# First chunk of a two-model kernel: its weights in two pieces, its high halves in front of the squares, its sums behind it

**Profile.** One profiled execution on the slowest core, in us unless ns is written; L12 is line 12 of the kernel. 1 busy time (PEld: TensorE's weight loads), 2 busy tenths in 40 slices (PEclk: granted clock), 3 DMA queues, 4 the chain that ended last, 5 costly groups with the idle time before them and its releaser, 6 DMA issues.

```text
span 3207.9 us, 36434 instructions
## 1 busy us (share of the span) xinstructions
PE 3145.3 (98%) x14951; PEld 2552.3 (80%) x14951; DVE 1984.2 (62%) x2667; ACT 1225.0 (38%) x1644; POOL 590.6 (18%) x461
## 2 busy tenths in 40 slices
PE   9999999999999999999999989999999999999998
PEld 6877788888887777888878866777888888878886
DVE  6555657666665556677656567765555589963433
ACT  4234442233432334422244355643433353442222
POOL 1000000000100010799961000002333000010000
PEclk9999999999999999999999999999999999999999
DMA  3222233454222222455432000022332422222221
GB/s 125 82 92 79 83 147 136 166 198 176 96 82 89 79 99 100 145 184 199 168 109 89 29 26 27 15 99 105 122 128 105 151 79 106 98 98 94 94 104 66
DMA packets 55621, 342.40 MB, mean 107 GB/s; under 512 B 5984, under 2 KB 7840, under 8 KB 18208
## 3 DMA queue, kind: packets, MB, share of 16 engines
q1 hardware_dynamic: 54080, 337.46, 29.1%
q10 hardware_dynamic: 1376, 2.62, 0.2%
HBM read 327.47 MB, written 12.58 MB: 106 GB/s over the span
## 4 chain that ended last, share of the span: by engine, by line
PE 75%; POOL 10%; DVE 9%; ACT 3%; issue 2%; DMA 0%; DVEq 0%; ACTq 0%; POOLq 0%
PE PS L264 74%; POOL FA L273 10%; DVE FA L281 1%; DVE wl L273 1%; ACT PB L270 1%; PE PS L267 1%; DVE UL L273 1%; DVE SC L273 1%; DVE PB L273 1%; DVE PS L273 1%; DVE SC L281 1%; ACT UH L270 1%; DVE UL L281 0%; ACT FA L270 0%; ACT SC L270 0%
## 5 line engine op out<-in xcount | busy, mean ns | idle before, releaser
L264 PE MATMUL PS<-UH,wh 128*128 128x512 f32 (+1 forms) x2104 | 831.1, 395 | 8.0 <-DVE wl L273 4.0
L264 PE MATMUL PS<-UH,wl 128*128 128x512 f32 (+1 forms) x2104 | 817.5, 389 | 0.0
L264 PE MATMUL PS<-UL,wh 128*128 128x512 f32 (+1 forms) x2104 | 816.9, 388 | 0.0
L273 DVE TENSOR_TENSOR wl<-raw,wh 128x2048 fp32r<-128x2048 f32 (+2 forms) x255 | 560.6, 2200 | 398.4 <-ACT wh L270 398.3
L264 PE MATMUL PS<-RH,wh 128*128 128x512 f32 (+2 forms) x1640 | 646.7, 394 | 7.1 <-DVE FA L281 3.2
L264 PE MATMUL PS<-RH,wl 128*128 128x512 f32 (+2 forms) x1640 | 640.1, 390 | 0.0
L264 PE MATMUL PS<-RL,wh 128*128 128x512 f32 (+2 forms) x1640 | 639.7, 390 | 0.0
L270 ACT ACTIVATE wh<-raw 128x2048 fp32r<-128x2048 f32 (+2 forms) x255 | 452.7, 1780 | 237.0 <-DMA raw<-in_wall 170.2
L264 PEld LDWEIGHTS PS<-UH,wh 128*128 128x128 f32 x2104 | 395.7, 188 | 114.0 <-issue 18.1
L264 PEld LDWEIGHTS PS<-UL,wh 128*128 128x128 f32 x2104 | 396.1, 188 | 82.5 <-issue 3.8
L264 PEld LDWEIGHTS PS<-UH,wl 128*128 128x128 f32 x2104 | 395.7, 188 | 82.6
(11 more groups left out here) (215 smaller groups left out, 3170.8 us busy)
## 6 DMA issues: line engine op xcount, KB each, us to landing
raw<-in_wall SPq DMA_DIRECT2D x224, 1024.0 KB, 4.8
FA<-in_wmod SPq DMA_DIRECT2D x48, 1024.0 KB, 4.8
raw<-in_wall SPq DMA_DIRECT2D x29, 512.0 KB, 3.5
kspec<-FA SPq DMA_DIRECT2D x8, 1024.0 KB, 7.0
FA<-kspec SPq DMA_DIRECT2D x8, 1024.0 KB, 6.8
PB<-in_window SPq DMA_DIRECT2D x16, 256.0 KB, 4.6
Hs<-in_xT ACTq DMA_DIRECT2D x4, 512.0 KB, 8.1
FA<-in_w SPq DMA_DIRECT2D x4, 512.0 KB, 5.7
```

Of the source, the lines that this page charges most:

```text
L264: return self.put(self.eng and self.eng.matmul(out, w, x, start=start, stop=stop, skip_group_check=True))
L273: return self.put(self.eng and self.eng.tensor_tensor(out, a, b, op))
```

**Timings so far.**

- median of 3 runs: 3210.53 us (3208.97 to 3211.22)
- the profiled execution: 3209.67 us
- its span, first to last instruction: 3207.9 us
- PE busy: 3145.3 us, 98% of the span
- DVE busy: 1984.2 us, 62%
- ACT busy: 1225.0 us, 38%
- POOL busy: 590.6 us, 18%
- mean granted TensorE clock: 0.993 of full speed
- first chunk's products on PE: 12.98 to 25.6 us
- first small head sums of PE: 48.20 us

**Reference program.**

```python
def rms_norm(x, g):
    xf = x.astype(jnp.float32)
    y = xf * lax.rsqrt(jnp.mean(xf * xf, axis=-1, keepdims=True) + EPS)
    return (y * g.astype(jnp.float32)).astype(x.dtype)
...
    for i in range(DEPTH):
        u = rms_norm(h, norm_mix_g[i])
        proj = u @ w_in[i]
        ...
        q1 = rms_norm(q[..., 0, :], q_norm_g[i])
        ...
        lam = (jnp.exp(jnp.sum(lam_q1[i].astype(jnp.float32) * lam_k1[i].astype(jnp.float32)))
               - jnp.exp(jnp.sum(lam_q2[i].astype(jnp.float32) * lam_k2[i].astype(jnp.float32)))
               + lam_init)
```

**Patch.** The first chunk's load is issued in two pieces of 512 KB, and ACT and DVE halve each piece by itself: the first piece ahead of the x tiles, the second behind tile 1. ACT makes all eight high halves of x ahead of all eight squares. DVE makes the lambdas' element products behind the low halves and no longer waits for the constants ahead of them. In PE's program the idle products are 13 in one run; the lambdas' small products stand behind the first chunk; the first chunk waits for the first piece's low half ahead of tile 0 and for the second's ahead of tile 4; the square sums go from behind the first chunk to behind the third tile of the second, and the spread from there to behind its sixth tile. PE's `layer` with its line 773 is as it was.

```diff
@@ -622,14 +622,17 @@
 
         def first_x(tag, keys, frees, n):
 
-            p.wait_ge("w_lo", tag)
+            if n:
+                p.wait_ge("w_lo", tag)
             if n in SHIFTED:
                 shift_products(tag, n)
             for key, fr in zip(keys, frees):
                 take(key, *fr)
-            if n == 0:
-                p.wait_ge("ld_con", 0)
             for k in range(8):
+                if n == 0 and k == 0:
+                    p.wait_ge("w0_lo", 0)
+                elif n == 0 and k == 4:
+                    p.wait_ge("w_lo", tag)
                 for e in x_made(n, k, True):
                     p.wait_ge(*e)
                 for m, key in enumerate(keys):
@@ -643,7 +646,8 @@
                 elif n and k == 5:
                     spread(n)
             if n == 0:
-                square_sums(0)
+                p.wait_ge("ld_con", 0)
+                lambdas()
 
         def second_x(tag, keys, frees, n):
 
@@ -658,6 +662,8 @@
                 if k < 7:
                     p.then_inc("early", (n, k))
                 if n == 0 and k == 2:
+                    square_sums(0)
+                if n == 0 and k == 5:
                     spread(0)
 
         def shift_products(tag, n):
@@ -1321,9 +1327,7 @@
                     group(key, ps(key), [(pair(("ho", j), 256 * k + 128 * m), R(k), [("ym_lo", k)]) for k in range(8)])
 
         p.wait_ge("idle", 0)
-        idle(10)
-        lambdas()
-        idle(7)
+        idle(13)
         for l in range(2):
             layer(l)
         second_attention()
@@ -1371,6 +1375,10 @@
             a.wait_ge(*h_made(n, k))
             if n in LATE or (n in TWICE and (n != 3 or k < 4)):
                 early_hi(n, k)
+            square(n, k)
+
+        def square(n, k):
+
             if k == 0:
                 if n in (2, 5):
                     a.wait_ge("r_x", (n // 3, 3, 7))
@@ -1963,9 +1971,18 @@
             a.dma_start(Hs[:, 2 * k:2 * k + 2, :], xv[:, 2 * k:2 * k + 2, :]).then_inc("ld_x%d" % k, 0, 16)
             if k == 0:
                 a.dma_start(CO[:, :], aps["consts"]).then_inc("ld_con", 0, 16)
-        w_hi(("qk", 0, 0), 0)
+        a.wait_ge("raw_0", 0)
+        first = whole(("qk", 0, 0)), pair(("qk", 0, 0), 0, 2048)[0]
+        a.activation(first[1][:, 0:1024], first[0][:, 0:1024], ACT.Copy).then_inc("w0_hi", 0)
         for k in range(8):
-            stream(0, k)
+            a.wait_ge(*h_made(0, k))
+            early_hi(0, k)
+            if k == 1:
+                a.wait_ge("raw0", ("qk", 0, 0))
+                a.activation(first[1][:, 1024:2048], first[0][:, 1024:2048], ACT.Copy).then_inc("w_hi", ("qk", 0, 0))
+                done[0] += 1
+        for k in range(8):
+            square(0, k)
         for l in range(2):
             a.wait_ge("sum", ("lam", l))
             x = XS[:, 16 + 6 * l:22 + 6 * l]
@@ -2813,14 +2830,19 @@
 
         v.memset(RL[:, 7, :].bitcast(F32), 1.0).then_inc("idle", 0)
         v.memset(SC[:, :, 0:16], 0.0)
+        whole0, (high, low) = whole(("qk", 0, 0)), pair(("qk", 0, 0), 0, 2048)
+        v.wait_ge("w0_hi", 0)
+        v.tensor_tensor(low[:, 0:1024], whole0[:, 0:1024], high[:, 0:1024].bitcast(F32), SUB).then_inc("w0_lo", 0)
         v.wait_ge("ld_par", 0)
-        v.wait_ge("ld_con", 0)
+        for k in range(8):
+            early_low(0, k)
+            if k == 1:
+                v.wait_ge("w_hi", ("qk", 0, 0))
+                v.tensor_tensor(low[:, 1024:2048], whole0[:, 1024:2048], high[:, 1024:2048].bitcast(F32), SUB).then_inc("w_lo", ("qk", 0, 0))
+                done[0] += 1
         for l in range(2):
             q, k = at[("lam_q1", l)], at[("lam_k1", l)]
             v.tensor_tensor(XS[:, 16 + 6 * l:18 + 6 * l], PR[:, q:q + 2], PR[:, k:k + 2], MUL).then_inc("lam_z", l)
-        w_lo(("qk", 0, 0), 0)
-        for k in range(8):
-            early_low(0, k)
         for l in range(2):
             layer(l)
         w_lo(("kv",), 2)
@@ -2978,8 +3000,12 @@
                     s.wait_ge("w_lo", before[0])
                 else:
                     s.wait_ge(*before[5])
-            s.dma_start(whole(tag), wall[offset[r]:offset[r] + p * n].rearrange("(p n) -> p n", p=p)).then_inc(
-                "raw%d" % (r % RAWS), tag, 16)
+            src = wall[offset[r]:offset[r] + p * n].rearrange("(p n) -> p n", p=p)
+            if r == 0:
+                s.dma_start(whole(tag)[:, 0:1024], src[:, 0:1024]).then_inc("raw_0", 0, 16)
+                s.dma_start(whole(tag)[:, 1024:2048], src[:, 1024:2048]).then_inc("raw0", tag, 16)
+                return
+            s.dma_start(whole(tag), src).then_inc("raw%d" % (r % RAWS), tag, 16)
 
         def modulation(l, i):
             if i >= 2:
```

**Effect.** Change in run time: +0.34%.

The changed kernel takes 3221.98 us (median of 7 runs) against 3209.1 for the kernel before in the same runs: the ratio is 1.0034, its 95% interval 1.0024 to 1.0044. One of the seven runs took 4520.32 us at a mean granted clock of 0.649 and is left out of the ratio; the other six took 3215.89 to 3222.58 us, 3221.0 in the median. The ratio makes the change some 11 us slower, 8 to 14 by the interval; forecast were 9.2, and 3219.7 us with a range from 3214.0 to 3224.5. The profiled execution has a span of 3220.2 us, 12.3 more than before. 10.3 of them are there by PE's first head sums; the rest of the kernel takes 3161.7 us against 3159.7.

What follows compares the result with a forecast made beforehand. It took the chain through PE and DVE's copy of the spread roots as the bound. Copy delay 6.0 plus two clock losses of 1.6 gave 9.2 us, added to the 3210.53 median: 3219.7 us, range 3214.0 to 3224.5.

Steps and rivals of the forecast that it cites:

- the copy of the roots: DVE's copy of the spread roots, at 32.61 us before: forecast 6.0 us later without clock loss, near 42 with it.
- First product: PE's start of the first chunk: 11.4 us instead of 12.98, 1.6 us sooner, set by the second weight half on DVE.
- Pace: First chunk: low halves at 0.74 us, PE bound, 10.9 us to 22.3; 3.3 us won up to its end.
- Second chunk's weights: Between first and second chunk: halving waits behind the exponentials, PE idle 5.2 us, second chunk at 27.5 against 27.32.
- Sums and spread: Within the second chunk: sums and three more tiles precede the copy, 11.1 us after chunk start instead of 5.29.
- Clock: After PE's gaps ahead of the first and second chunks: half clock costs 1.6 us each, bounds 0 and 3.2 each.
- long low stretches: Rival: clock stays low twice as long after a gap, or the third chunk brings another stretch; some 13 us, 3223.5, chance 0.12.
- Adds of POOL: Adds before ACT's squares: last square at 22.3 (pace 1.33 us) or 24.1 (1.70); slower adds 1.4 us only without clock loss.
- Full pass to the end: From DVE's copy to PE's head sums: each microsecond of delay arrives at the head sums, forecast at 57 instead of 48.20.
- 6.0 + 1.6 + 1.6: The forecast's sum up to the head sums: 6.0 us later copy plus two clock losses of 1.6, 9.2 us in all.

Runs made afterwards that it cites:

- exponentials behind the half: Changed kernel with ACT's high half of chunk 1 ahead of the two exponentials instead of behind them: 3215.37 us, 1.0019 to the kernel before.
- the kernel with 3155.7: Changed kernel without PE's wait for chunk 0's whole low half at the head of its layer: 3216.52 us, 1.0019 to the kernel before.
- the five with 3160.3 to 3161.0: Changed kernel with gaps filled (3215.4 us), sums and spread put back (3213.9), ACT's half first (3215.37), or all mended plus earlier chunk 2 half (3212.46); before, ACT reordered (3213.95).
- the two with 3163.6: Kernel before with 45 more idle products ahead of the first chunk: 3220.69 us; changed kernel with all priced steps mended: 3209.88 us.
- the order of ACT alone: Kernel before with only ACT's eight high halves of x moved ahead of the eight squares: 3213.95 us, 1.0010 to the kernel before.

**Why the prediction was right.**

It named the copy of the roots as the number that counts, and each step of its sum shows in the trace; of the clock's term the cause was right, the size was not.

- *First product*: 11.4 forecast, 11.32 measured, set by the second half of the weights behind two low halves. Without line 773's wait it is 9.39. The gap ahead of it was 4.25 us for the 3.95 forecast, as the idle products ended at 7.08 and not at 7.45.
- *Pace*: low halves of 0.74 us were forecast for DVE without POOL beside it; six took 4.06 us. PE doesn't wait between the tiles of the first chunk.
- *Second chunk's weights*: 5.2 us without work forecast, 4.89 measured. With the exponentials behind the half, chunk 2 starts 3.0 us sooner.
- *Sums and spread*: 5.8 us forecast. Put back, they give 6.65 together with a cheaper low stretch; in the kernel with exponentials behind the half, without a low stretch on chunk 2, the way from its start to the copy was 11.2 us against the 11.1 of the sum.
- *Clock*: this term was too small. Twice 1.6 were forecast, 2.7 and 2.0 measured; with the gaps filled, 4.6 went. Both stretches lasted 6.8 us, as the rival "long low stretches" had it, but each began before the products that it hit, by 1.3 and 2.7 us. That twice 1.6 came as near as it did is luck in part: the forecast had stretches half as long that lie on products wholly. The measured 3221.98 us stand between the forecast's 3219.7 and that rival's 3223.5, and the time alone would not part the two.
- *Adds of POOL*: 1.33 us from add to add forecast for adds that run alone, 1.43 measured (8.55 for six), 1.68 before beside DVE. The rule of the Trainium skill ("SBUF — State Buffer", "Who interferes with whom"), by which only the overlap slows them, is the nearer of the two paces (the last square was over at 22.8 instead of 22.3). It hid, as the sum said, since the exponentials were released at 25.2 only.
- *Full pass to the end*: head sums at 58.48 for the 57 forecast; delaying PE alone by 9.0 us cost 9.9.

So 6.0 + 1.6 + 1.6 was 5.6 + 2.7 + 2.0 = 10.3. The other 2.0 us of the profiled executions lie behind the head sums, where the change touches nothing. Behind the head sums the clock was at half for 27.3 us before the change and for 34.1 after it, leaving out the last 30 us (worked out from its mean in rows of 1 us). The 6.8 us more, at half the pace, are 3.4 us of work by estimate, against 2.0 to be explained. Of the stretches that make the difference, take two: PE's wait for the same low half, 1.8 us near 1654 before and 2.0 us near 1664 after, was followed by the full clock in the one and by a low stretch in the other; a second stretch, near 2850, has none to answer it before, though the eight other kernels all have one there. First the changed kernel's stretches, then the other's:

```profile
1665.00:1668.00 3.00, 2.49 (x6) 0.58 1.08 411
2850.00:2852.00 2.00, 2.00 (x6) 0.50 0.00 0
```

```profile
1656.00:1660.00 4.00, 4.00 (x19) 1.00 1.03 414
2838.00:2842.00 4.00, 4.00 (x22) 1.00 0.24 33
```

Over all kernels of the table that rest of the span goes from 3155.7 to 3163.6 us without any order in the delay, but roughly in the order of the time at half clock: 17.1 us of it in the kernel with 3155.7, 30.7 in the five with 3160.3 to 3161.0, 34.1 and 37.5 in the two with 3163.6. That the change brought these two stretches, and that they would come in each execution, was not shown.

**What to carry to other kernels.**

To start the first products sooner is worth only what reaches the next thing that the chain waits for; follow the gain through each engine's written order to that point, and look above all at small instructions that keep their place there while what they wait for is moved behind other work. A wait at the head of a function can undo a finer wait inside it. An engine that stands still ahead of real work pays twice where its clock follows its activity, so what is moved out of a gap should leave something in it.

**What the runs showed of the hardware.**

Two gaps of PE of 2.0 us (without the wait at the head, and near 2130 in the kernel before) were followed by low stretches of 3.4 us, those of 4.3 and 4.4 us in the changed kernel by 6.8 us each, although products stood back to back from 11.32 and 29.79 on; the 1.4 us gap of the kernel with the exponentials behind the half was followed by none. The length of the gap alone doesn't give that of the stretch: with the order of ACT alone, waits of 1.1 and 1.2 us, with only the small products of the square sums between them, came with a low stretch of 6.8 us, from 26.4 to 33.2. DVE's halves of 128 x 2048 elements and POOL's adds of 128 x 512 hold each other up: an add took 1.3 us without one (1.43 from add to add), 2.9 us beside one such half, and three took 7.58 us beside two, while the second half took 2.75 instead of 2.29. The first ten idle products took 4.63 us although the granted clock reads 1.00 there, about the half-clock pace; in the kernel with idle products in the gaps the rows count six of them from 5.0 to 6.0 us, where the kernel before has three, so 30 took only 8.52 us.
